# Softmax normalisation in attention: the multiplication by the inverse row sum moves from VectorE to ScalarE

## The chip, the cores and the metric

The kernel runs on one core of a Trainium2 chip. The metric is device time in microseconds (us) for one execution of the whole program. Engines are named as in the profile: PE is TensorE, DVE is VectorE, ACT is ScalarE, POOL is GpSimd, SP is SyncE.

## The reference, cut to what matters

The program is three transformer layers in sequence on 512 tokens of width 1024, in float32: projections, a state-space mixer, an expert layer, four gated feed-forward blocks, and several attentions. Only the softmax attentions are touched. Each of them computes, per head,

```
sc = q @ k.T * scale            # plus a relative-position bias in the first one
sc = where(chunk mask, sc, -inf)
p  = softmax(sc, axis=-1)       # exp(sc - max) / sum
p  = p[first] - lam * p[second] # in the differential attention only
o  = p @ v
```

There are seven calls: one with a bias (8 heads), one over 256 memory rows with 256-wide heads ("memory", 4 heads), one differential attention (8 half-heads, every second one times a factor), two latent attentions (8 heads each), and two cross attentions over 256 memory rows (4 heads each). Together they are 44 heads.

## The kernel before

`attention` (line 812) takes a list of heads. A unit is one head and one block of 128 queries, four units to a head, so there are 176 units in all. In a causal call the units of a head have 128, 256, 384 and 512 keys ("unit 0" to "unit 3" below); in the memory and cross calls all have 256.

Each engine has its own instruction order, written out by hand; semaphores connect them. For each step u of the loop:

- PE (lines 838 to 884) makes the scores of unit u (`score`, line 847), then transposes the probabilities of unit u-2 (`turn`, line 857), and once a head, behind the transposes of the next head's unit 1, multiplies the previous head's transposed probabilities by the values (`mix`, line 871). `turn` waits for the semaphore `weighed`. PE works through this list in order.
- DVE (lines 886 to 933) prepares unit u (`shift`: the bias is added where there is one, line 897; masked scores of a causal call are set, line 900; the negative row maximum is taken, line 901). Then it normalises unit u-1 (`weigh`: reciprocal of the row sum, line 908, and the multiplication of the probabilities in place, line 912, or line 914 where the head has a factor). Once a head it copies the finished output out of PSUM (`draw`, line 922). `link` makes DVE wait for the end of the instruction that it wraps.
- ACT (lines 935 to 964) takes the exponential of unit u with its row sum (`expo`, line 943), then copies the transposed probabilities of unit u-2 to SBUF (`copy`, line 954).

Score banks and probability buffers are three deep. `score` waits until the exponential three units back has been taken; `expo` waits until the transposes three units back are done. The page calls the score banks `bank`, the row statistics `small`, and the probabilities `arena` (in the first call `hT`).

Of the kernel before, what the change touches and what calls it, by code (L numbers as in the profile page):

```python
# [16 lines left out]
ALU = mybir.AluOpType  # L17
ACT = mybir.ActivationFunctionType
# [52 lines left out]
def build(nc, pages_dram, mats_dram, cols_dram, x_dram, mem_dram, bias_dram, rope_dram, ssm_dram,  # L71
          lam_dram, keys_dram, vecs_dram, spread_dram, gate_dram, acts_dram, out, cols, n_pages):
    with ExitStack() as ctx:
# [50 lines left out]
        inverted = sig("inverted")  # L124
# [19 lines left out]
        scored = sig("scored")  # L144
# [667 lines left out]
        def attention(heads, nkeys, causal, bias=None, prob=None, turned_at=1536, table_at=5632):  # L812
# [14 lines left out]
            with nc.Block() as block:  # L827
                if bias is not None:
                    @block.sync
                    def _(sp):  # L830
                        for h in range(len(heads)):
                            if h >= 2:

                                sp.wait_ge(shifted.sem, shifted.at(TB * (h - 1)))
                            sp.dma_start(table[:, h % 2, :], bias(h)).then_inc(drawn.sem, 16)
                            sp.wait_ge(drawn.sem, drawn.at(16 * (h + 1)))

                @block.tensor
                def _(pe):
                    def score(u):  # L840
                        h, qb = units[u]
                        if u >= 3:

                            pe.wait_ge(exped.sem, exped.at(u - 2))
                        q, k = heads[h][0], heads[h][1]
                        for c in range(len(q)):
                            last = nc.tensor.matmul(bank[u % 3][:, 0:span[qb]], q[c][:, qb * P:qb * P + P],  # L847
                                                    k[c][:, 0:span[qb]], start=(c == 0), stop=(c == len(q) - 1))
                        last.then_inc(scored.sem, 1)

                    def turn(u):
                        h, qb = units[u]
                        pe.wait_ge(weighed.sem, weighed.at(u + 1))
                        if u >= 2:
                            pe.wait_ge(copied.sem, copied.at(u - 1))
                        for kb in range(span[qb] // P):
                            last = nc.tensor.transpose(bank[3 + u % 2][:, kb * P:kb * P + P],
                                                       prob[:, u % 3, kb * P:kb * P + P], mat(IDENT))
                        last.then_inc(turned.sem, 1)

                    def mix(h):
                        q, k, v, factor, outs, begin, end = heads[h]
                        pe.wait_ge(copied.sem, copied.at(TB * (h + 1)))
                        if begin and h >= 1:

                            pe.wait_ge(drawn2.sem, drawn2.at(sum(x[6] for x in heads[:h])))
                        for o in range(len(outs)):
                            for kb in range(nb):
                                q0 = kb * P if causal else 0
                                m = outs[o].shape[0]  # L870
                                last = nc.tensor.matmul(bank[5 + o][0:m, q0:SEQ], v(kb)[o],
                                                        probT[:, h % 2, kb, q0:SEQ],
                                                        start=(begin and kb == 0),
                                                        stop=(end and kb == nb - 1))
                        last.then_inc(mixed.sem, 1)

                    n = len(units)
                    for u in range(n + 4):
                        if u < n:
                            score(u)  # L880
                        if 2 <= u < n + 2:
                            turn(u - 2)
                        if u >= 4 and (u - 4) % TB == TB - 1:
                            mix((u - 4) // TB)

                @block.vector
                def _(dve):
                    link = Dve(dve, dve_step)

                    def shift(u):  # L890
                        h, qb = units[u]
                        s = bank[u % 3]
                        dve.wait_ge(scored.sem, scored.at(u + 1))
                        if bias is not None:
                            if qb == 0:
                                dve.wait_ge(drawn.sem, drawn.at(16 * (h + 1)))
                            link(nc.vector.tensor_tensor(s[:, 0:span[qb]], s[:, 0:span[qb]],
                                                         table[:, h % 2, 512 - span[qb]:512], ALU.add))
                        if causal:
                            link(nc.vector.memset(s[0:64, span[qb] - 64:span[qb]], NEG))  # L900
                        nc.vector.tensor_reduce(top[:, u % 8:u % 8 + 1], s[:, 0:span[qb]], AXX, ALU.max,  # L901
                                                negate=True).then_inc(shifted.sem, 1)

                    def weigh(u):
                        h, qb = units[u]
                        inv = inverse[:, u % 8:u % 8 + 1]
                        dve.wait_ge(exped.sem, exped.at(u + 1))
                        link(nc.vector.reciprocal(inv, total[:, u % 8:u % 8 + 1]))
                        p = prob[:, u % 3, 0:span[qb]]
                        factor = heads[h][3]  # L910
                        if factor is None:
                            ins = nc.vector.tensor_scalar(p, p, inv, None, ALU.mult)
                        else:
                            ins = nc.vector.tensor_scalar(p, p, inv, factor, ALU.mult, ALU.mult)
                        ins.then_inc(weighed.sem, 1)

                    def draw(h):
                        q, k, v, factor, outs, begin, end = heads[h]
                        if end:
                            dve.wait_ge(mixed.sem, mixed.at(h + 1))  # L920
                            for o in range(len(outs)):
                                last = nc.vector.tensor_copy(outs[o], bank[5 + o][0:outs[o].shape[0], :])
                            last.then_inc(drawn2.sem, 1)

                    n = len(units)
                    for u in range(n + 5):
                        if u < n:
                            shift(u)
                        if 1 <= u < n + 1:
                            weigh(u - 1)  # L930
                        if u >= 5 and (u - 5) % TB == TB - 1:
                            draw((u - 5) // TB)
                    link.end()

                @block.scalar
                def _(act):
                    def expo(u):
                        h, qb = units[u]
                        act.wait_ge(shifted.sem, shifted.at(u + 1))
                        if u >= 3:  # L940

                            act.wait_ge(turned.sem, turned.at(u - 2))
                        nc.scalar.activation(prob[:, u % 3, 0:span[qb]], bank[u % 3][:, 0:span[qb]], ACT.Exp,  # L943
                                             bias=top[:, u % 8:u % 8 + 1],
                                             accum_out=total[:, u % 8:u % 8 + 1]).then_inc(exped.sem, 1)

                    def copy(u):
                        h, qb = units[u]
                        act.wait_ge(turned.sem, turned.at(u + 1))
                        if h >= 2:  # L950

                            act.wait_ge(mixed.sem, mixed.at(h - 1))
                        k = span[qb] // P
                        nc.scalar.activation(
                            probT[:, h % 2, 0:k, qb * P:qb * P + P],
                            bank[3 + u % 2][:, 0:k * P].rearrange("p (k q) -> p k q", k=k),
                            ACT.Copy).then_inc(copied.sem, 1)

                    n = len(units)
                    for u in range(n + 2):  # L960
                        if u < n:
                            expo(u)
                        if u >= 2:
                            copy(u - 2)
            n = len(units)
            for s in (scored, shifted, exped, weighed, turned, copied):
                s.close(n)
            mixed.close(len(heads))
            drawn2.close(sum(x[6] for x in heads))
# [1227 lines left out]
```

## Time and profile before

| | |
|---|---|
| median of 3 runs | 5007.88 us (5006.88 to 5009.6) |
| the profiled execution | 5013.48 us, of it 5011.7 us from first to last instruction (span) |
| mean granted PE clock over the span | 0.966 of full speed |
| busy share | PE 93%, DVE 44%, ACT 29%, POOL 39% |

A row of the page or of a view names the engine, the line of the kernel (L912), the operation, output and inputs, and then counts and times. "Idle before" is how long the engine stood still ahead of the instruction, with what ended it. The granted clock is given as a share of 2.4 GHz, so 0.50 is the 1.2 GHz level. In the views that merge, neighbouring instructions of one line are one row, with their count behind an x. A row of windows gives start and end, length, busy time of PE, PEld, DVE, ACT and POOL with counts (or of PE alone), granted clock, DMA share, GB/s. A float32 matrix product is two PE instructions.

### The profile page before, as it was taken

What the parts mean: (1) busy time and instruction counts of PE and PEld (TensorE: products, weight loads), DVE (VectorE), ACT (ScalarE), POOL (GpSimd) and SP (SyncE); (2) the same over time, 40 slices, a digit from 0 to 9 for tenths busy, and PEclk for the clock granted to TensorE, in tenths of its full rate; (3) what the DMA queues carried; (4) which work ended last, traced back from release to release, by engine and by line L of the source; (5) the groups of instructions that cost most, each with busy time, mean ns of one, the idle gap of its engine ahead of it and who ended that gap; (6) DMA issues with size and microseconds to landing.
All of it is one profiled execution on the core that took longest, in us unless ns stands there. A gap on an engine that the chain in (4) does not pass through costs nothing. (4 is left out here: it accounts for less than half of the span.)

```text
span 5011.7 us, 51455 instructions
## 1 busy us (share of the span) xinstructions
PE 4679.7 (93%) x19788; PEld 3541.3 (71%) x19788; DVE 2190.3 (44%) x4484; ACT 1463.9 (29%) x2202; POOL 1938.3 (39%) x884
## 2 busy tenths in 40 slices
PE   7767889999999999999999989899999998888999
PEld 6224758888888788888788745678878874355787
DVE  8697346973333233333441252344234235654440
ACT  2302332334444211111322234332222231333321
POOL 3054414356666444444444400334444431012443
PEclk9788999999999999999999989999999999999999
DMA  3001313445555655555222200212222221012222
GB/s 114 26 30 47 114 47 101 128 137 180 177 173 170 205 184 189 186 190 180 92 93 97 97 26 7 93 66 94 96 90 97 93 88 43 17 43 68 92 93 84
DMA packets 212739, 519.22 MB, mean 104 GB/s; under 512 B 16912, under 2 KB 82704, under 8 KB 209680
## 3 DMA queue, kind: packets, MB, share of 16 engines
q1 hardware_dynamic: 128016, 448.82, 27.0%
q10 hardware_dynamic: 84480, 67.12, 4.3%
q8 instruction: 158, 2.59, 0.2%
q14 instruction: 85, 0.70, 0.0%
HBM read 446.66 MB, written 69.21 MB: 103 GB/s over the span
## 5 line engine op out<-in xcount | busy, mean ns | idle before, releaser
L187 POOL TENSOR_TENSOR ring_rounded<-ring,highs_rounded 128x1024 fp32r<-128x1024 f32 x687 | 1684.0, 2453 | 2725.1 <-ACT highs_rounded L181 2712.5
L385 PE MATMUL bank<-arena_rounded,ring_rounded 128*128 128x512 f32 (+1 forms) x4488 | 1781.8, 397 | 91.2 <-DVE hT_rounded L403 41.2
L387 PE MATMUL bank<-arena_rounded,highs_rounded 128*128 128x512 f32 (+1 forms) x4488 | 1780.1, 397 | 0.0
L181 ACT ACTIVATE highs_rounded<-ring 128x1024 fp32r<-128x1024 f32 x687 | 727.7, 1061 | 2049.6 <-PE bank L387 1610.2
L386 PE MATMUL bank<-hT_rounded,highs_rounded 128*128 128x512 f32 x3128 | 1228.3, 393 | 0.0
L385 PEld LDWEIGHTS bank<-arena_rounded,ring_rounded 128*128 128x128 f32 x4488 | 852.9, 190 | 283.6 <-issue 86.0
L387 PEld LDWEIGHTS bank<-arena_rounded,highs_rounded 128*128 128x128 f32 x4488 | 851.5, 190 | 199.1
L386 PE MATMUL bank<-arena_rounded,highs_rounded 128*128 128x512 f32 (+1 forms) x2112 | 822.1, 389 | 0.0
L386 PEld LDWEIGHTS bank<-hT_rounded,highs_rounded 128*128 128x128 f32 x3128 | 593.1, 190 | 141.5
L386 PEld LDWEIGHTS bank<-arena_rounded,highs_rounded 128*128 128x128 f32 x2112 | 401.4, 190 | 90.9
L1251 DVE TENSOR_TENSOR arena<-qT,arena 128x512 f32<-128x512 f32 x64 | 150.7, 2354 | 372.2 <-ACT qT L1216 371.6
L1742 DVE TENSOR_SCALAR arena<-mats,arena 128x128 f32<-128x128 f32 x512 | 154.3, 408 | 344.3 <-PE bank L1551 344.2
L381 DVE CAST arena_rounded<-arena 128x512 fp32r<-128x512 f32 x128 | 54.7, 428 | 378.4 <-PE bank L387 378.0
L1634 ACT ACTIVATE arena<-bank 128x512 f32<-128x512 f32 x128 | 76.5, 597 | 481.2 <-PE bank L387 481.2
L1258 DVE SCALAR_TENSOR_TENSOR xT<-bank,xT 128x512 f32<-128x512 f32 x32 | 22.1, 691 | 423.3 <-PE bank L387 423.2
L385 PE MATMUL bank<-qT_rounded,ring_rounded 128*128 128x512 f32 x512 | 203.2, 397 | 0.0
L387 PE MATMUL bank<-qT_rounded,highs_rounded 128*128 128x512 f32 x512 | 199.7, 390 | 0.0
L1756 DVE TENSOR_TENSOR arena<-arena 128x512 f32<-128x512 f32 x128 | 97.4, 761 | 157.6 <-DMA arena<-gate_table 151.1
L847 PE MATMUL bank<-kT,qT 128*128 128x256 f32 (+7 forms) x384 | 145.2, 476 | 20.3 <-PEq L713 20.3
L943 ACT ACTIVATE arena<-bank,small 128x256 f32<-128x256 f32 (+3 forms) x144 | 73.3, 509 | 269.3 <-DVE small L901 268.4
L1602 ACT ACTIVATE qT<-bank 128x512 f32<-128x512 f32 x128 | 134.4, 1132 | 22.9 <-PE bank L1551 22.9
L1551 PEld LDWEIGHTS bank<-arena 128*128 128x128 f32 x1024 | 125.9, 191 | 5.9
(325 smaller groups left out, 4654.9 us busy)
## 6 DMA issues: line engine op xcount, KB each, us to landing
ring<-pages_in SPq DMA_DIRECT2D x687, 512.0 KB, 3.3
act_table<-arena SPq DMA_DIRECT2D x128, 256.0 KB, 3.9
gate_table<-qT SPq DMA_DIRECT2D x16, 2048.0 KB, 7.2
arena<-act_table ACTq DMA_DIRECT2D x128, 256.0 KB, 3.9
arena<-gate_table ACTq DMA_DIRECT2D x32, 1024.0 KB, 8.7
arena<-ssm_in SPq DMA_DIRECT2D x16, 256.0 KB, 2.6
arena<-mem_in SPq DMA_DIRECT2D x3, 1024.0 KB, 4.8
arena<-spread_in SPq DMA_DIRECT2D x5, 512.0 KB, 4.4
```

The costliest lines, as they stand in the source:

```text
L181: nc.scalar.activation(f32r(page_high(p)), slot(p), ACT.Copy).then_inc(masked_pages.sem, 1)
L187: nc.gpsimd.tensor_tensor(f32r(slot(p)), slot(p), part_of(page_high(p)), ALU.subtract).then_inc(split_pages.sem, 1)
L385: low_last = nc.tensor.matmul(out, f32r(w_low), f32r(x_high), start=start, stop=False)
L386: nc.tensor.matmul(out, f32r(w_high), f32r(x_low), start=False, stop=False)
L387: return low_last, nc.tensor.matmul(out, f32r(w_high), f32r(x_high), start=False, stop=stop)
L847: last = nc.tensor.matmul(bank[u % 3][:, 0:span[qb]], q[c][:, qb * P:qb * P + P], k[c][:, 0:span[qb]], start=(c == 0), stop=(c == len(q) - 1))
L1251: nc.vector.tensor_tensor(w_low(f), w_high(f), up_scaled, ALU.mult).then_inc(made2.sem, 1)
L1551: last = nc.tensor.matmul(bank[4 + b][:, k * P:k * P + P], one1[:, b, k, :], one2[:, b, k, :], start=True, stop=True)
L1602: nc.scalar.activation(wide[:, h % 2, :, k * quad:k * quad + quad].rearrange("p j t -> p t j"), bank[4 + q % 4][:].rearrange("p (t j) -> p ...
L1634: nc.scalar.activation(kept[:, r % 2, :], bank[r % 2][:], ACT.Gelu).then_inc(made.sem, 1)
L1742: last = nc.vector.tensor_scalar(one1[:, b, k, :], iota, turnedT[:, 1, t:t + 1], turnedT[:, 0, t:t + 1], ALU.is_equal, ALU.mult)
L1756: nc.vector.tensor_tensor(raw[:, r % 3, :].rearrange("p (h t) -> p h t", h=n_half), acts_in[:, b, :].rearrange("p (h t) -> p h t", h=n_hal ...
```

## The change

DVE keeps only the reciprocal of the row sum (times the factor, in heads that have one, as one more small instruction behind a `link`), and raises a new use of the semaphore `inverted`. ACT gets a step `weigh(u - 1)` between `expo(u)` and `copy(u - 2)`: it waits for `inverted` and multiplies the probabilities in place with an Identity activation whose scale operand is the column of inverse sums. That instruction raises `weighed`, for which PE's transposes wait as before. No DMA and no buffer is changed.

```diff
                         inv = inverse[:, u % 8:u % 8 + 1]
                         dve.wait_ge(exped.sem, exped.at(u + 1))
-                        link(nc.vector.reciprocal(inv, total[:, u % 8:u % 8 + 1]))
-                        p = prob[:, u % 3, 0:span[qb]]
+                        ins = nc.vector.reciprocal(inv, total[:, u % 8:u % 8 + 1])
                         factor = heads[h][3]
-                        if factor is None:
-                            ins = nc.vector.tensor_scalar(p, p, inv, None, ALU.mult)
-                        else:
-                            ins = nc.vector.tensor_scalar(p, p, inv, factor, ALU.mult, ALU.mult)
-                        ins.then_inc(weighed.sem, 1)
+                        if factor is not None:
+                            link(ins)
+                            ins = nc.vector.tensor_tensor(inv, inv, factor, ALU.mult)
+                        ins.then_inc(inverted.sem, 1)
...
+                    def weigh(u):
+                        h, qb = units[u]
+                        p = prob[:, u % 3, 0:span[qb]]
+                        act.wait_ge(inverted.sem, inverted.at(u + 1))
+                        nc.scalar.activation(p, p, ACT.Identity, scale=inverse[:, u % 8:u % 8 + 1]) \
+                          .then_inc(weighed.sem, 1)
...
                         if u < n:
                             expo(u)
+                        if 1 <= u < n + 1:
+                            weigh(u - 1)
                         if u >= 2:
                             copy(u - 2)
```

## Rows read from the trace of the kernel before

**Rows 1.** The page, part 1: busy time, share of the span, instructions.
```profile
PE 4679.7 (93%) x19788; PEld 3541.3 (71%) x19788; DVE 2190.3 (44%) x4484; ACT 1463.9 (29%) x2202; POOL 1938.3 (39%) x884
```

**Rows 2.** Windows: bias, memory, differential, second latent, second cross call.
```profile
172.00:254.20 82.20, 68.53 (x208) 30.01 (x208) 53.29 (x169) 30.40 (x96) 0.00 (x0) 0.83 0.09 26
651.50:688.30 36.80, 34.30 (x128) 21.40 (x128) 16.96 (x54) 13.43 (x48) 0.00 (x0) 0.95 0.00 1
2948.00:3013.70 65.70, 62.68 (x208) 32.50 (x208) 37.62 (x133) 30.42 (x96) 0.00 (x0) 0.86 0.00 1
...
4394.50:4455.00 60.50, 52.84 (x208) 26.15 (x208) 39.26 (x137) 30.30 (x96) 0.00 (x0) 0.96 0.00 1
4584.80:4609.10 24.30, 20.04 (x80) 10.90 (x80) 15.69 (x52) 13.22 (x48) 0.00 (x0) 1.00 0.00 1
```

**Rows 3.** Timeline, one head of the second latent attention: start, duration, engine, line.
```profile
4422.28 0.11 DVE L900 MEMSET bank<- 64x64 f32 x1 [1.77 <-PE bank L847]
...
4422.76 0.37 ACT L943 ACTIVATE arena<-bank,small 128x128 f32<-128x128 f32 x1 [1.68 <-DVE small L901]
4422.83 0.49 DVE L912 TENSOR_SCALAR arena<-arena,small 128x512 f32<-128x512 f32 x1
...
4423.11 0.48 ACT L954 ACTIVATE arena<-bank 128x384 f32<-128x384 f32 x1
...
4423.37 0.66 PE L857 MATMUL bank<-mats,arena 128*128 128x128 f32 x4 [0.41 <-DVE arena L912]
...
4423.86 0.81 PE L847 MATMUL bank<-kT,qT 128*128 128x384 f32 x2
...
4424.88 0.11 DVE L900 MEMSET bank<- 64x64 f32 x1
...
4425.62 0.58 ACT L943 ACTIVATE arena<-bank,small 128x384 f32<-128x384 f32 x1
4425.69 0.36 DVE L912 TENSOR_SCALAR arena<-arena,small 128x256 f32<-128x256 f32 x1
...
4426.10 0.44 PE L857 MATMUL bank<-mats,arena 128*128 128x128 f32 x2
4426.19 0.27 ACT L954 ACTIVATE arena<-bank 128x128 f32<-128x128 f32 x1
...
4428.77 0.49 PE L847 MATMUL bank<-kT,qT 128*128 128x128 f32 x2
...
4429.34 0.11 DVE L900 MEMSET bank<- 64x64 f32 x1 [1.77 <-PE bank L847]
```

**Rows 4.** Lines L295 and L396, ScalarE's Identity with a column as scale: duration min/median/max.
```profile
L295 ACT ACTIVATE arena<-qT,params x12: 492/494/512, 123.2 to 141.0; 128x256 f32<-128x256 f32 x12
...
L396 ACT ACTIVATE arena_rounded<-xT,col x88: 702/707/722, 10.4 to 4640.3; 128x512 fp32r<-128x512 f32 x88
```

**Rows 5.** Timeline of ScalarE at a table load and the Identity after it.
```profile
443.47 1.28 ACT L1406 ACT_TABLE_LOAD   x1
...
452.12 2.56 ACT L396 ACTIVATE arena_rounded<-hT,col 128x512 fp32r<-128x512 f32 x4 [3.08 <-PEq L1407]
```

**Rows 6.** Timeline, score and next VectorE step: bias, differential, cross call.
```profile
221.84 0.91 PE L847 MATMUL bank<-kT,qT 64*128 64x384 f32 x2
...
223.21 0.56 DVE L897 TENSOR_TENSOR bank<-bank,arena 128x384 f32<-128x384 f32 x1
...
2984.00 0.11 DVE L900 MEMSET bank<- 64x64 f32 x1 [0.66 <-PE bank L847]
...
3268.27 0.60 PE L847 MATMUL bank<-kT,qT 128*128 128x256 f32 x2
...
3269.24 0.42 DVE L901 TENSOR_REDUCE small<-bank 128x1 f32<-128x256 f32 x1
```

**Rows 7.** Windows over two neighbouring heads of the bias call, PE alone.
```profile
212.80:221.20 8.40, 7.13 (x26) 1.00 0.09 32
221.20:231.10 9.90, 8.69 (x26) 0.83 0.09 26
```

More of the change, by code:

```diff
@@ L965, in attention @@
             n = len(units)
-            for s in (scored, shifted, exped, weighed, turned, copied):
+            for s in (scored, shifted, exped, inverted, weighed, turned, copied):
                 s.close(n)
```

## The prediction

> **What bounds the kernel now.** I read the page's engine shares first: PE is busy 93% of the span, VectorE 44%, ScalarE 29% [rows 1]. This says nothing about the attentions, so next come windows over them [rows 2]. One call of each kind is shown, and the first latent and the first cross call are like the second. With those the seven calls last 354 us, and in none is VectorE or ScalarE busy all the time. PE is busy 93 to 95% of the memory and differential calls, and 82 to 87% of the others. The change can therefore act only through the order of waits, and that is read in a timeline of one head [rows 3].
>
> Count from the row at 4422.28, where VectorE starts on unit 0 of a head because PE has just made its scores. VectorE multiplies unit 3 of the head before (ends 1.04), PE transposes it from 1.09, then makes unit 2's scores (1.58 to 2.39). VectorE, still occupied, takes unit 2 at 2.60. Then come maximum, reciprocal and the multiplication of unit 1 (3.41 to 3.77), and PE transposes unit 1 at 3.82. Next PE does the mix and the scores of the next unit 0, and VectorE starts again at 7.06. So it is a closed loop: PE works in order, the transposes of units 3 and 1 stand in front of what the loop needs next, and both wait for the multiplication. The multiplication is on the path, not only VectorE's busy time.
>
> **The change, step by step.** Taken from VectorE: 176 multiplications (0.49 us at 512 keys, 0.36 at 256 [rows 3]). Added on ScalarE: 176 Identity activations. The nearest rows, same form but other tiles, are 0.494 us for 256 columns and 0.707 for 512 [rows 4]. As bounds I take the plain copies out of PSUM, 0.48 for 384 and 0.27 for 128, and Exp, 0.58 for 384 [rows 3]; against 0.60 interpolated for Identity they leave 0.12 less or nothing. I take the Identity rows, because scale column and SBUF source are the same.
>
> First wait, unit 3. Its Identity stands behind unit 0's exponential. That starts at 0.48 (4422.76), and ScalarE starts its next instruction 0.35 later (4423.11) [rows 3]. So Identity runs from 0.83 to 1.54, and with 0.05 to PE's start (as now) the transposes begin at 1.59, not 1.09: 0.50 late. The scores of unit 2 keep their distance (0.49 to start, 0.81 long) and end at 2.89. VectorE takes them 0.08 later (as at 4428.77 + 0.49 and 4429.34), at 2.97 in place of 2.60. It had been the late one by 0.12, so that much of the delay is absorbed, and 0.38 stays. VectorE itself is free sooner, without three multiplications and with nothing behind a link, which gives nothing, as it now waits for PE.
>
> Second wait, unit 1. From unit 2's start to its exponential is 0.74 (4424.88, 4425.62), then 0.57 to ScalarE's next start (4426.19), 0.49 for Identity [rows 4], 0.05 to PE: 1.85. Now it is 1.22 (4424.88 to 4426.10) [rows 3]. That adds 0.63. Sum for a head of a latent call: 1.01 us on 7.06.
>
> The rest costs nothing in the loop. The wait for the reciprocal is met: it is issued before the exponential ends. Queued behind Identity on ScalarE are the copy of unit u-2 and the next exponential; the copy of unit 3 is due only at the mix. Behind the start of unit 1's transposes there are 3.24 us (4426.10 to 4429.34) in which ScalarE has one exponential, one Identity and one copy left, under 2 us; without that cover a delay there would add to the loop. VectorE's extra small product in heads with a factor takes about as long as a reciprocal and lies beside the exponential. DMAs are not touched.
>
> The other calls have the same chain with other slack in front of unit 2 [rows 6]. Bias: scores end at 222.75, the addition starts at 223.21, so about 0.38 of the 0.50 is absorbed; 0.12 + 0.63 = 0.75 a head. Differential: VectorE already waits for PE there (0.66 idle), so all 0.50 counts, less 0.1 in heads whose old multiplication took a factor: about 1.05. Cross: scores end at 3268.87, VectorE starts at 3269.24, slack 0.3; with delays like those of the latent call, 0.2 + 0.6 = 0.8, an estimate. Memory: PE is busy 93% [rows 2], so most is covered; 0.2, between 0 and 0.8.
>
> Sum: latent 16 heads x 1.01 = 16.2; bias 8 x 0.75 = 6.0; differential 8 x 1.05 = 8.4; cross 8 x 0.8 = 6.4; memory 4 x 0.2 = 0.8; together 37.8 us. At the start of most calls PE runs at the 1.2 GHz level and is busy throughout, so about 3 us stay hidden there: **35 us**. If Identity were 0.12 shorter, two waits in each of 40 heads give 10 us back, 25.
>
> **PE's clock.** The loop's delay is idle time of PE. Two neighbouring bias heads show what that may do [rows 7]: one takes 8.40 us with PE busy 85% at a granted 1.00; the next 9.90 at 0.83, because the clock fell to its 1.2 GHz level as the mix began, after PE had stood idle several times, and rose again after a stretch without a gap. A fall thus costs 1.5 us. After the change a latent call has 52.8 us of PE work in 60.5 + 8 (77%), a cross call 20.0 in 24.3 + 3.2 (73%) [rows 2], a bias head 7.1 in 9.15 (78%): all below that 85%. But the cross call holds 1.00 at 82% [rows 2], so share alone doesn't decide. I take a fall in a third of the 34 heads that now run warm (20 of the latent and cross heads, most differential ones, four of bias): 12 x 1.5 = **18 us**; bounds 0 and 34 x 1.5 = 51. The Trainium skill ("TensorE: Matmul & The Clock Gate", section "A second HAM failure mode: psum-queue depth-cycling") says that frequent short idling between groups of matrix products makes the clock go back and forth. By that rule alone every warm head would fall; the bias heads agree, the cross call at a steady 1.00 does not.
>
> **Sum.** 35 + 18 = 53 us. On the profiled execution (5013.5, of it 5011.7 span) that is 5066; this execution is 5.6 above the median of the runs shown, so against 5007.9 I predict **5061 us**.
>
> **Rivals.**
> (B) The loop lengthens but the clock stays as it is: 5008 + 35 = 5043. For it: the cross call at 82% never fell. Against: the idle pieces grow to some 0.9 us, as long as those ahead of the falls in the bias call.
> (C) The clock falls in nearly every head: 5008 + 35 + 51 = 5094. Against: the differential call starts at 95% busy and can lose more.
> (D) The delay is hidden: PE's work at the 1.2 GHz level or VectorE's relief covers it, 5008. The memory call speaks for it, the loop of rows 3 against it.
> (E) Faster: VectorE's own chain decides when unit 1 is transposed. Then each head loses three multiplications from the chain, 1.1 us (0.49 for unit 3, 0.36 for unit 1, somewhat less than that for unit 0); with 32 causal heads 35 us, 4973. It decides if ScalarE delivers each product no later than VectorE does now. In rows 3 it can't: unit 1's product waits for unit 2's exponential, which starts just as VectorE starts multiplying today (4425.62, 4425.69).
> (F) Identity and Exp need different tables, so each unit pays two loads of 1.28 us [rows 5]: 176 x 2.56 = 451 us, 5459. Against: in rows 5 Identity runs after another function's load without one of its own.
>
> The Trainium skill ("ScalarE: Activation LUTs", section "Table sets: the hidden batching unit") has identity in every table set; by that F adds nothing.
>
> **How the numbers follow.** Forecast 0.50 (own range 5048 to 5080, a fall in 4 to 24 heads), B 0.21, C 0.18, D 0.05, E 0.05, F 0.01. The range for 8 in 10 holds the forecast, B down to a shorter Identity (5008 + 25 = 5033, rounded down) and C at its centre: 5030 to 5096. What a measurement of this kernel can tell from no change is about 0.2%, 10 us: faster is E, 0.05; the same is D, 0.05; slower is the rest, 0.90.
>
> **What would show it.** In a latent head after: Identity at 512 columns near 0.71 us, right behind unit 0's exponential; PE's transposes of unit 3 about 1.6 after VectorE's first instruction and of unit 1 about 4.8; head to head 8.1 in place of 7.06. PE should wait for ScalarE's new line, and VectorE for PE at each unit 2. Granted clocks of the latent and cross windows below 0.96 and 1.00 are the second term; unchanged clocks mean B. It is wrong if unit 1's transposes stay within 4.0 of the start, or if table loads stand between exponentials.

## The result and the profile after

The changed kernel takes 5050.03 us (median of 6 runs, 5044.37 to 5052.46) against 5008.74 for the kernel before (6 runs, 5002.26 to 5015.14): ratio 1.0081, 95% interval 1.0068 to 1.0094, or +41 us (34 to 47). The forecast was 5061, range 5030 to 5096.

The profiled execution took 5044.37 us, span 5042.6. The page's first part, the row that answers to [rows 1]:

```profile
PE 4674.6 (93%) x19788; PEld 3539.7 (70%) x19788; DVE 2136.8 (42%) x4324; ACT 1536.0 (30%) x2378; POOL 1937.2 (38%) x884
```

VectorE has 54 us less to do and ScalarE 72 us more; PE's work is the same, and yet the kernel is longer. As before, these shares don't say why. The timeline of one head of the second latent call, the rows that answer to [rows 3] (start, duration, engine, line; L847 scores, L857 transposes, L941 exponential, L949 the new Identity, L959 copy, L900 VectorE's first step on a unit):

```profile
4447.78 0.11 DVE L900 MEMSET bank<- 64x64 f32 x1 [3.15 <-PE bank L847]
...
4448.25 0.37 ACT L941 ACTIVATE arena<-bank,small 128x128 f32<-128x128 f32 x1 [2.11 <-DVE small L901]
4448.61 0.71 ACT L949 ACTIVATE arena<-arena,small 128x512 f32<-128x512 f32 x1
...
4449.37 0.66 PE L857 MATMUL bank<-mats,arena 128*128 128x128 f32 x4 [0.91 <-ACT arena L949]
4449.86 0.81 PE L847 MATMUL bank<-kT,qT 128*128 128x384 f32 x2
...
4450.76 0.11 DVE L900 MEMSET bank<- 64x64 f32 x1 [1.24 <-PE bank L847]
...
4451.49 0.58 ACT L941 ACTIVATE arena<-bank,small 128x384 f32<-128x384 f32 x1 [0.57 <-DVE small L901]
4452.07 0.50 ACT L949 ACTIVATE arena<-arena,small 128x256 f32<-128x256 f32 x1
...
4452.61 0.44 PE L857 MATMUL bank<-mats,arena 128*128 128x128 f32 x2 [0.93 <-ACT arena L949]
...
4455.85 0.11 DVE L900 MEMSET bank<- 64x64 f32 x1 [3.18 <-PE bank L847]
```

Count from 4447.78, as [rows 3] were counted from 4422.28. Unit 3's transposes start at 1.59 (before 1.09), VectorE takes unit 2 at 2.98 (2.60), unit 1's transposes start at 4.83 (3.82), and the next head begins at 8.07 (7.06). Both transposes were released by line L949, and VectorE now waits for PE at unit 2. Over the whole run, that line's view gives the durations (ns, minimum, median, maximum) and who waited for it (us, times); the 32 of the bias call, in another buffer, stand in a row of their own there:

```profile
L949 ACT ACTIVATE arena<-arena,small x144: 387/496/722, 665.6 to 4635.4; 128x256 f32<-128x256 f32 x72, 128x128 f32<-128x128 f32 x24, 128x384 f32<-128x384 f32 x24, 128x512 f32<-128x512 f32 x24
...
  PEld bank L857: 143.1, 130
  PE bank L857: 65.3, 88
```

Windows over the calls, PE alone (window, length, PE busy, granted clock, DMA share, GB/s): bias, memory, differential, first cross, second latent. They answer to [rows 2].

```profile
172.00:260.00 88.00, 70.35 (x208) 0.81 0.09 24
661.00:701.00 40.00, 35.72 (x128) 0.96 0.00 0
2957.00:3031.00 74.00, 64.64 (x208) 0.84 0.00 1
3274.00:3300.00 26.00, 19.83 (x80) 1.00 0.00 0
...
4417.00:4483.00 66.00, 51.15 (x206) 0.97 0.00 1
```

PE is busy 77% of the latent and 76% of the cross window, and the granted clock is no lower than before (0.97 and 1.00). The clock term of the prediction is missing where most of it was expected. In the bias and differential windows the granted clock is a little lower than before (0.81 against 0.83, 0.84 against 0.86).

From the first score of a call to the start of its last output copy, the seven calls took 348.9 us before and take 387.5 after: bias +6.2, memory +1.9, differential +9.6, latent +7.6 and +7.0, cross +3.1 and +3.2, together +38.6. The rest of the span was 7.7 us shorter in this execution than in the one profiled before; the change doesn't touch it, and such a difference lies within the spread of the runs.

### The profile page after: what moved, and what is told of

Read it like the earlier page. It is cut to its first block and busy times, and to the rows that moved or that the text cites. A ratio compares the mean times of both kernels' runs of the same rounds, so it can differ in the third digit from the quotient of the medians.

```text
span 5042.6 us, 51471 instructions
## 1 busy us (share of the span) xinstructions
PE 4674.6 (93%) x19788; PEld 3539.7 (70%) x19788; DVE 2136.8 (42%) x4324; ACT 1536.0 (30%) x2378; POOL 1937.2 (38%) x884
## 5 line engine op out<-in xcount | busy, mean ns | idle before, releaser
L847 PE MATMUL bank<-kT,qT 128*128 128x256 f32 (+7 forms) x384 | 146.9, 481 | 21.2 <-PEq L713 21.2
L941 ACT ACTIVATE arena<-bank,small 128x256 f32<-128x256 f32 (+3 forms) x144 | 73.2, 508 | 243.5 <-DVE small L901 242.5
L740 PE MATMUL bank<-arena,mats 128*32 128x512 f32 (+1 forms) x168 | 86.4, 673 | 47.5 <-ACT arena L726 47.2
```

The lines of the kernel that those rows point to most:

```text
L740: last = nc.tensor.matmul(bank[0][0:32, 0:long[u]], mats[:, WINDOW, window + 30 - 2 * u:window + 62 - 2 * u], sq[:, u % 2, c, 0:long[u]], ...
```

## The experiments

Each is compared with the kernel before, run on the same chip, where nothing else is said. Call lengths are measured as above, in one profiled execution each, so they hold that execution's clock as well: with unit 2 alone, which is expected to cost nothing, the bias call was 3.5 us longer.

**Which unit costs.** Only the unit with index MOVED of each head is multiplied on ScalarE; the other three stay on VectorE. Four kernels, MOVED = 0 to 3.

```
                     def weigh(u):                       # VectorE
+                        if qb == MOVED:
+                            ins = nc.vector.reciprocal(inv, total[:, u % 8:u % 8 + 1])
...
+                            ins.then_inc(inverted.sem, 1)
+                            return
...
+                        if 1 <= u < n + 1 and units[u - 1][1] == MOVED:
+                            weigh(u - 1)                # ScalarE, behind expo(u)
```

> The kernel before, with only unit 0 of each head (44 of 176 multiplications) moved to ScalarE. Theory 'place in the loop': PE transposes unit 0 directly ahead of unit 3's scores and unit 1's transposes, and VectorE's exponential order puts the product behind unit 1's exponential; in a latent head the transposes move from 2.65 us after the head's start to 3.14, and unit 3's scores, now in front of unit 1's transposes, push those from 3.82 to 4.33. About +0.5 us a head in the latent and cross calls, +0.4 in half of the differential heads, +0.1 in the bias call: +14 to +18 us. Rival 'work': the loss is in proportion to the time ScalarE gains (0.39 of 2.19 us a causal head, so 18% of the 41 us that the change cost): +7. Rival 'number': a quarter each, +10.

> The kernel before, with only unit 1 of each head moved to ScalarE. Theory 'place in the loop': this product is the last thing ahead of the mix; it waits for unit 2's exponential (0.57 to the next start on ScalarE) and takes 0.49, so the transposes start 1.70 us after unit 2's maximum begins, not 1.07: +0.63 us in latent, bias and half of the differential heads, +0.5 in the others and in cross heads: +22 to +26 us. Rival 'work': 0.49 of 2.19, 23%: +9. Rival 'number': +10.

> The kernel before, with only unit 2 of each head moved to ScalarE. Theory 'place in the loop': this product is made while PE does the mix (2.4 us) and is not wanted before the mix ends, so nothing is late: 0 us, between -2 and +2. Rival 'work': 0.60 of 2.19, 27%: +11. Rival 'number': +10.

> The kernel before, with only unit 3 of each head moved to ScalarE. Theory 'place in the loop': the transposes of unit 3 start 0.50 us later; unit 2's scores stand behind them, and what remains after the slack ahead of VectorE's unit 2 is 0.38 in a latent head, 0.12 in a bias head, 0.5 in a differential head, 0.2 in a cross head: +11 to +14 us. Rival 'work': 0.71 of 2.19, 32%, the largest of the four: +13. Rival 'number': +10. This run alone doesn't tell them apart; the row of four does.

Measured against 5009.14 (24 runs): unit 0 5017.81 (ratio 1.0014, 1.0004 to 1.0023), unit 1 5039.75 (1.0058, 1.0044 to 1.0072), unit 2 5013.94 (1.0005, 0.9996 to 1.0014), unit 3 5022.84 (1.0023, 1.0013 to 1.0034). By the ratios +7, +29, +3 (not told from nothing) and +12. Neither the number of instructions nor their size orders these; the place in the loop does. Unit 2's transposes come behind the mix, and nothing clear of noise is lost by them (-2 to 7). Unit 1 (22 to 36 by its interval) and unit 3 (7 to 17) agree with the expectation; unit 0 (2 to 12) cost less than its 14 to 18.

**The same work, earlier.** The changed kernel, but ScalarE multiplies unit u-1 ahead of the exponential of unit u.

```
+                        if 1 <= u < n + 1:
+                            weigh(u - 1)
                         if u < n:
                             expo(u)
-                        if 1 <= u < n + 1:
-                            weigh(u - 1)
```

> The changed kernel with ScalarE's two steps exchanged: the multiplication of unit u-1 stands ahead of the exponential of unit u, not behind it. Same instructions, same durations. Theory 'place in the loop': unit 1's product now follows the reciprocal (about 0.53 us after it is issued is replaced by 0.2), so its transposes start 1.22 us after unit 2's maximum begins (1.70 in the changed kernel, 1.07 before), and unit 3's transposes at 1.32 (1.59; 1.09). Left over against the kernel before: about 0.25 us a latent head, 0.15 bias, 0.45 differential, 0.16 cross: +10 us (+5 to +15), so some 30 of the 41 us come back. Rival 'work' (ScalarE's multiplication is longer and ScalarE has more to do): nothing comes back, +35 to +45.

Measured: 5013.71 against 5010.83, ratio 1.0008 (0.9999 to 1.0017), so 0 to 9 us where 10 (5 to 15) was expected. All 176 Identities are still there, and most of the loss is gone. The rival that the work itself costs falls. What is left is spread: in the profiled execution, the slowest of the eleven (5020.87), the calls are 15.6 us longer than before, bias 3.1, differential 3.6, each latent 2.0 or 2.1 and each cross call 2.5. A cross call has only four heads, so it loses most for each head. Its timeline (the reciprocal is L908; the copy, which runs between the exponential and the product, is left out):

```profile
3283.12 0.45 ACT L941 ACTIVATE arena<-bank,small 128x256 f32<-128x256 f32 x1
...
3283.69 0.16 DVE L908 RECIPROCAL small<-small 128x1 f32<-128x1 f32 x1 [0.28 <-ACT arena L941]
3283.89 0.51 ACT L949 ACTIVATE arena<-arena,small 128x256 f32<-128x256 f32 x1
...
3284.31 0.45 ACT L941 ACTIVATE arena<-bank,small 128x256 f32<-128x256 f32 x1
...
3284.88 0.17 DVE L908 RECIPROCAL small<-small 128x1 f32<-128x1 f32 x1 [0.29 <-ACT arena L941]
```

Here a loop of exponential, reciprocal and product closes over ScalarE in 1.19 us a unit (3283.12 to 3284.31), since the product now stands in front of the next exponential and waits for VectorE's reciprocal (it starts 0.04 behind the reciprocal's end). With the copy in the gap, ScalarE is busy through all of these 1.19 us, so in this stretch it has no slack left. Before the change, exponentials in such a head followed each other by 1.05 and 0.79.

**The first wait alone, on VectorE.** The kernel before, with unit 3's multiplication ahead of VectorE's steps on the next head's unit 0.

```
+                        if u < n and u % TB == 0 and u > 0:
+                            weigh(u - 1)
                         if u < n:
                             shift(u)
-                        if 1 <= u < n + 1:
+                        if 1 <= u < n + 1 and (u == n or u % TB > 0):
                             weigh(u - 1)
```

> The kernel before (VectorE multiplies) with one exchange on VectorE: at the edge between two heads the normalisation of unit 3 stands ahead of the preparation of the next unit 0, which waits for the end of the mix; VectorE has stood idle there for 1.8 us. Theory 'place in the loop': PE's transposes of unit 3 wait for nothing, unit 2's scores follow, VectorE reaches unit 2 at 2.07 in a latent head instead of 2.60. Gain about 0.5 us a latent and bias head, 0.4 a cross head, 0.1 a differential head (PE is full there), 0.2 a memory head: -17 us (-10 to -20). Rival 'VectorE's busy time decides': not a single instruction is removed, so 0.

Measured: 4988.84 against 5010.83, ratio 0.9954 (0.9941 to 0.9968): 22 us less by the medians (16 to 30 by the interval), somewhat more than the 10 to 20 expected, and the fastest kernel of this study. PE's timeline of one latent head:

```profile
4400.34 0.60 PE L847 MATMUL bank<-kT,qT 128*128 128x256 f32 x2
4400.78 0.60 PE L857 MATMUL bank<-mats,arena 128*128 128x128 f32 x4
4401.21 0.81 PE L847 MATMUL bank<-kT,qT 128*128 128x384 f32 x2
...
4403.61 0.44 PE L857 MATMUL bank<-mats,arena 128*128 128x128 f32 x2
...
4406.93 0.60 PE L847 MATMUL bank<-kT,qT 128*128 128x256 f32 x2
```

Unit 3's transposes (4400.78) follow unit 1's scores without a wait, where PE stood idle for 0.41 us in [rows 3], and the head takes 6.59 us (4400.34 to 4406.93) in place of 7.06. The transposes of unit 3 are on the loop, and moving that product earlier shortens it, as moving it later lengthened it.

**The same exchange on both engines.** The changed kernel, with that exchange in VectorE's and in ScalarE's order.

> The changed kernel with the same exchange at the edge between heads on VectorE (reciprocal of unit 3 ahead of the next unit 0) and on ScalarE (multiplication of unit 3 ahead of the next unit 0's exponential). The other multiplications stay behind the exponential. Theory 'place in the loop': the first wait goes, the second (+0.63) stays, and unit 2 is reached some 0.5 earlier: +0.1 us a latent head, -0.1 bias, +0.5 differential, 0 cross against the kernel before: +5 us (0 to +12). Rival 'work': all 176 multiplications are on ScalarE, so +35 to +45.

Measured: 5028.68 against 5010.83, ratio 1.0039 (1.0026 to 1.0053), +18 us by the medians (13 to 27 by the interval): a miss, 18 where 5 (0 to 12) was expected. ScalarE's timeline of a head (L951 is the Identity, L961 the copy):

```profile
4433.37 0.56 DVE L901 TENSOR_REDUCE small<-bank 128x1 f32<-128x384 f32 x1
...
4433.61 0.39 ACT L951 ACTIVATE arena<-arena,small 128x128 f32<-128x128 f32 x1
...
4433.90 0.58 ACT L961 ACTIVATE arena<-bank 128x512 f32<-128x512 f32 x1
...
4434.38 0.58 ACT L943 ACTIVATE arena<-bank,small 128x384 f32<-128x384 f32 x1
```

VectorE has unit 2's maximum at 4433.93, but the exponential starts at 4434.38, because unit 0's Identity and unit 3's copy stand in front of it. With the PE's wait for unit 3 gone, ScalarE's own queue sets unit 1's product; the estimate had left those two instructions out.

**More of the same.** The changed kernel with a second Identity (times one) behind each.

```
                         nc.scalar.activation(p, p, ACT.Identity, scale=inverse[:, u % 8:u % 8 + 1]) \
-                          .then_inc(weighed.sem, 1)
+                          .then_inc(act_step.sem, 1)
+                        act.wait_ge(act_step.sem, act_step.at(u + 1))
+                        nc.scalar.activation(p, p, ACT.Identity, scale=gcol("one")).then_inc(weighed.sem, 1)
```

> The changed kernel with a second Identity activation (scale 1) behind each multiplication on ScalarE, waiting for the first one; PE's transposes wait for the second. It asks what the clock of PE does when the idle pieces grow. Theory 'place in the loop': +0.77 us in front of unit 3's transposes and +0.55 in front of unit 1's, so about 1.3 us a head over the changed kernel, +55, 5105 us with the clock as it is; a latent head then takes some 9.4 us with PE idle a third of it. If the idle share decides, the clock falls in the latent and cross calls as well and the time goes to 5120 to 5150.

Measured: 5130.71 (2 runs), ratio 1.0243 (1.0224 to 1.0261). That lies in the range expected if the clock falls too, but the falls are not where the expectation put them, in the latent and cross calls. Windows tell which calls pay what (bias, differential, both latent, PE alone; the last one lies in the second cross call):

```profile
169.00:279.00 110.00, 87.97 (x207) 0.63 0.07 20
2981.00:3075.00 94.00, 80.24 (x206) 0.69 0.00 1
4318.00:4398.00 80.00, 56.58 (x208) 0.90 0.00 1
4479.00:4559.00 80.00, 57.76 (x208) 0.89 0.00 1
...
4714.00:4721.00 7.00, 5.23 (x17) 0.76 0.01 2
```

The clock is at 0.63 and 0.69 in the two calls where PE is busy 80 and 85%, and at 0.90 and 0.89 in the two where it is busy 71 and 72%. So neither the share of busy time nor the longer gaps decide alone. In the rows one thing differs on PE: the scores of the bias and differential calls have operands of 64 rows (64*128 in [rows 6]), those of the latent and cross calls of 128. That is no full protection: the second latent and the second cross call of the doubled kernel each fell for a few us once they had run at 1.00 (granted 0.76 from 4518 to 4525 and from 4714 to 4721).

**The rows of the scores.** Four kernels, one run each: the latent calls' scores cut to 64 rows, or the bias and differential calls' scores widened to 128, on the doubled and on the changed kernel. Neither the order nor any wait is touched. The kernels leave out part of a score or add two heads' scores, so the values in these calls are others.

```
-            attention([([Q(8 * half_ + h)], [MK(h)],                      # latent
+            attention([([Q(8 * half_ + h)[0:64, :]], [MK(h)[0:64, :]],

-        attention([([pair(Q, h)], [pair(K, h)],                           # bias; differential alike
+        attention([([Q(h // 2)], [K(h // 2)],
```

> The kernel with two Identity activations for each unit; in the two latent calls the scores use only the first 64 of the 128 rows of queries and keys (the other rows' part of the score is left out). What waits for what is the same. Theory (rows): PE's clock falls where the score's operands have 64 rows, as in the bias and differential calls, where the doubled kernel had a mean granted clock of 0.63 and 0.69; the latent calls, 0.90 and 0.87 over the whole call there and 1.00 once warm, go below 0.75 and are some 12 to 25 us longer each. Rival (gaps): the falls come from where PE stands idle in a head, and the latent heads simply have the harmless gaps; clock of the latent calls at 0.87 to 0.90 as it was, lengths within 2 us.

> The kernel with two Identity activations for each unit; in the bias and differential calls the scores use all 128 rows of queries and keys instead of the 64 of one head (so two heads' scores are summed: the output differs). Theory (rows): the mean granted clock of the bias call rises from 0.63 to 0.85 or more and of the differential call from 0.69 to 0.85 or more, and they take some 85 and 80 us in place of 110 and 94; total about 5090 against 5131. Rival (gaps): clock and lengths of both calls stay within 0.05 and 4 us.

> The changed kernel, with the latent calls' scores on 64 rows only (the other rows' part of the score is left out). Theory (rows): the latent calls' mean granted clock falls from 0.97 to 0.85 or less and each is 6 to 14 us longer than its 67: this would be the clock term of the prediction, which these calls escaped by the shape of their scores. Rival (gaps): 0.97 and 67 us within 2.

> The changed kernel, with the bias and differential calls' scores on 128 rows (two heads' scores summed: the output differs). Theory (rows): the bias call's mean granted clock goes from 0.81 to 0.90 or more and its length from 87 to some 78 us; the differential call's from 0.84 to 0.88 or more. Rival (gaps): both clocks within 0.03 of 0.81 and 0.84.

Windows of PE alone. The doubled kernel with 64 rows in the latent calls (both of them):

```profile
4321.00:4417.00 96.00, 80.12 (x210) 0.71 0.00 1
4498.00:4593.00 95.00, 81.53 (x208) 0.69 0.00 1
```

The doubled kernel with 128 rows in the bias and differential calls:

```profile
172.00:262.00 90.00, 56.93 (x208) 0.91 0.09 24
2965.00:3043.00 78.00, 53.19 (x208) 0.93 0.00 1
```

The changed kernel with 64 rows in the latent calls:

```profile
4276.00:4352.00 76.00, 66.51 (x208) 0.84 0.00 1
4436.00:4512.00 76.00, 66.83 (x208) 0.84 0.00 1
```

The changed kernel with 128 rows in the bias and differential calls:

```profile
170.00:248.00 78.00, 53.94 (x208) 0.96 0.10 28
2947.00:3011.00 64.00, 49.30 (x208) 0.97 0.00 1
```

All four go the way of the theory. The clock follows the rows, both ways: 0.90 falls to 0.71 in the doubled kernel's latent calls (some 16 us longer each), 0.63 rises to 0.91 in its bias call (21 us shorter). In the changed kernel each latent call becomes 9 to 10 us longer, and the bias and differential calls 9.7 us shorter each. The totals follow: 5160.58 and 5094.82 against 5130.71; 5072.29 and 5028.57 against 5050.03. These are single runs on another chip, where the kernel before took 5014.01. The rival, that each call merely has harmless or harmful gaps, falls: the gaps' causes were the same.

Not all of the difference is the clock. Late in the second latent call with 64 rows, at a granted 1.00:

```profile
4485.32 0.66 PE L857 MATMUL bank<-mats,arena 128*128 128x128 f32 x4 [0.57 <-ACT arena L949]
4485.91 0.91 PE L847 MATMUL bank<-kT,qT 64*128 64x384 f32 x2
...
4493.58 0.66 PE L857 MATMUL bank<-mats,arena 128*128 128x128 f32 x4 [0.57 <-ACT arena L949]
```

Such a head takes 8.26 us (4485.32 to 4493.58), where the changed kernel's takes 8.07, because a 64-row score is 0.10 us longer at the same clock (0.91 against 0.81 at 384 keys) and two scores of each head lie on the loop. That makes some 1.5 us of the 9 to 10; the rest came while the clock was at its lower level. Likewise heads at 1.00 take 9.2 us with 64 rows and 9.0 with 128 in the bias call, 8.1 and 7.7 in the differential call, so some 1.5 and 3 us of the 9.7 are not the clock either.

Five-us windows of the changed kernel with 64 rows, in the second latent call, show how:

```profile
4440.00:4445.00 5.00, 4.05 (x10) 0.50 0.01 3
4445.00:4450.00 5.00, 5.00 (x11) 0.50 0.00 0
4450.00:4455.00 5.00, 5.00 (x12) 0.59 0.00 0
4455.00:4460.00 5.00, 4.43 (x17) 1.00 0.01 3
4460.00:4465.00 5.00, 4.37 (x11) 0.66 0.00 0
4465.00:4470.00 5.00, 4.33 (x17) 1.00 0.00 0
```

The call stays at the 1.2 GHz level while PE works without a gap (two windows, 4445 to 4455), goes to 2.4 GHz at the end of the second, falls back between 4460 and 4465 and rises again. With 128 rows (the changed kernel itself) the clock rose in the same place behind a window with PE busy 2.76 of 5.00 us, and didn't fall again:

```profile
4415.00:4420.00 5.00, 2.76 (x6) 0.50 0.00 0
4420.00:4425.00 5.00, 2.97 (x13) 0.96 0.00 0
4425.00:4430.00 5.00, 4.10 (x15) 1.00 0.01 3
4430.00:4435.00 5.00, 4.09 (x22) 1.00 0.01 3
```

## Why the prediction was right, and which term was not

**The loop.** Right, step by step: Identity at 512 columns takes 0.71 us and stands right behind unit 0's exponential; 1.59, 2.98, 4.83 and 8.07 where 1.59, 2.97, about 4.83 and 8.07 were forecast. By calls, forecast and measured: latent 16.2 and 14.6, bias 6.0 and 6.2, differential 8.4 and 9.6, cross 6.4 and 6.3, memory 0.8 and 1.9, less 3 at the cold starts (contained in the measured lengths). Together 35 and 38.6. Heads at a granted 1.00, from first score to first score, show the loop without the clock: latent 7.05 and 7.18 before by turns and 8.07 after, bias 8.4 and 9.2, differential 7.1 and 8.1, cross 5.4 and 5.8 before and 6.8 and 6.5 after. So a head lost about 0.95, 0.8, 1.05 and 1.0 us, where 1.01, 0.75, 1.05 and 0.8 were forecast. That both waits count, and which of them more, is shown by the four single units and by the two exchanges, not only read from the trace.

**The clock.** This is the term that was mis-sized: 18 us forecast, some 2 to 4 found. By subtraction it is 38.6 less 35, in which every other error lies too. By heads, four fall behind their cold start in the changed kernel (three bias heads at 10.6, 11.2 and 11.2 us against 9.2 without a fall, one differential head at 9.8 against 8.1), where three bias heads fell before (two of them at 10.0 against 8.4). PE's busy time for the same products agrees: 1.8 us more in the bias window, 2.0 more in the differential one, and no more in the latent one [rows 2]. Either way it is a small part of 18.

The step that failed is "a fall in a third of the 34 heads that now run warm (20 of the latent and cross heads ...)": none of the latent and cross windows shows a fall after its cold start. The price of a fall held, 1.5 us forecast and 1.4 to 2.0 measured; the number of falls didn't. (The 34 itself doesn't add up from its list: 20, four and at most eight differential heads are 32.) What happens in bias heads [rows 7] was carried to calls whose scores have other operands. The signs were in the rows: falls in the bias call with 64*128 scores, a steady 1.00 in the cross call with 128*128 [rows 2, 6, 7]. The prediction noted the cross call but not what set it apart. With 64 rows the same latent calls do lose 9 to 10 us each, most of it to the clock, so the mechanism exists; at these waits the calls escaped it by the rows of their scores. The Trainium skill ("TensorE: Matmul & The Clock Gate", section "A second HAM failure mode: psum-queue depth-cycling") tells of a kernel in which frequent short idling makes the clock go back and forth. The traces here agree in the calls with 64 rows (0.81 and 0.84 in the changed kernel) and not in its latent and cross calls with 128.

That 5050 also lies just inside the forecast's own range of 5048 to 5080 is luck: that range stood for 4 to 24 falling heads, and one head more than before fell. What carried the number is the loop; the wide range, 5030 to 5096, had room for it without the clock.

**The rivals.** B, the loop without the clock, is what happened in the latent and cross calls, and its 5043 is nearer to 5050 than the forecast is. C, falls everywhere, is refuted by the same windows. D and E fall with the head at 8.07 and with 5050: VectorE's relief bought nothing, since it waits for PE. F falls because exponential and Identity follow each other at 0.36 us (4448.25, 4448.61) with no load between.

**Still open.** Unit 0's cost was taken about twice too high, and why is not shown; its eleven runs spread from 5007 to 5026. The four single units add up to more than the whole, 7 + 29 + 3 + 12 = 51 us against 41, but with intervals of some 5 us on either side of each, this difference is not clear of noise. In the profiled executions the bias call is 10.5 us longer with unit 1 alone and 6.2 with all four, so the falls of its clock shift as well; how much of the difference is that was not separated. The fall of the clock in two 128-row calls of the doubled kernel was not followed up.

## What to carry to other kernels

An in-order queue prices an instruction by what stands in front of it and who waits behind: the same 176 multiplications cost 41 us behind the next exponential and about 4 in front of it, where their interval still holds no loss, and moving 37 of the old ones (unit 3 of every head that has a next one) a place earlier on VectorE gained 22. Where a product feeds the bound engine's next step, find the loop in the timeline first and count the idle engine's share last. Don't carry the number of clock falls from one call to another unless their PE operands have the same shape.

## What the runs showed of the hardware

Not expected: PE's granted clock changed with the rows of the score operands, at equal order and waits (one run of each kernel). The same call stood at 0.97 with 128 rows and 0.84 with 64 (latent), and at 0.81 with 64 and 0.96 with 128 (bias), though the slower one had PE busy for the larger share (88% against 77%, and 80% against 69%). A 64-row score also took 0.10 us longer than a 128-row one at the same clock. What in the shape does it (rows at work, the longer score, what lies between the products, or the values, which change with the rows) wasn't separated, nor was a 64-row score padded with zeros to 128 tried, which would keep the result.
